# Casting all tiles of the first feed-forward straight into their SBUF slots, the first eight for two blocks

## The edit

Before, ten feed-forward tiles of block 0 and both of the output projection were cast into their slots and stored; the other six (2, 3, 6, 4, 5, 7) were cast from DRAM to DRAM in one stage (wy) early on, and loaded as images in block 0 and after. Now all 16 are cast into their slots in block 0. The first eight in order (TWICE: 2, 3, 6, 4, 5, 7, 10, 8) aren't stored there; they are cast into their slots from float32 once more in block 1 and stored then. Their loads in blocks 2 and 3 wait for those stores.

```diff
--- before.py
+++ after.py
@@ -80,8 +80,8 @@
     MRING += [("f", _k - 1, 0)] + _m[:1] + [("f", _k - 1, 1)] + _m[1:]
 
 
-FIRST_CASTS = [0, 1] + ff_tiles(0)
-DIRECT = [("f", 0, j) for j in FIRST_CASTS[:2] + FIRST_CASTS[8:]]
+TWICE = ff_tiles(0)[:8]
+DIRECT = [("f", 0, j) for j in [0, 1] + ff_tiles(0)] + [("f", 1, j) for j in TWICE]
 PLACE = {t: ("fr", i) for i, t in enumerate(FRING)}
 PLACE.update({t: ("mr", i) for i, t in enumerate(MRING)})
 PLACE.update({loaded: PLACE[t] for t, loaded in KEPT.items()})
@@ -104,6 +104,11 @@
 def cast_in(tile):
 
     return KEPT.get(tile, tile)[:2] == ("m", 0) or tile in DIRECT
+
+
+def stored(tile):
+
+    return cast_in(tile) and not (tile[:2] == ("f", 0) and tile[2] in TWICE)
 
 
 def image_of(tile):
@@ -360,8 +365,6 @@
     later(75.0, "ws", 0, ("m", 0, 1))
     later(40.0, "ln", 0, 0)
     later(90.0, "ln", 0, 1)
-    for j in FIRST_CASTS[2:8]:
-        later(41.0, "wy", 0, j)
     for s in stages:
         while todo and min(todo)[0] <= now:
             x = min(todo)
@@ -434,7 +437,7 @@
         for t in last.get(s, ()):
             if tile_after(t):
                 todo.append((now + 9.5 if tile_after(t) == ("f", 0, 0) else now if tile_after(t) in DIRECT else max(now, use[tile_after(t)] - 16.0), tile_after(t)))
-        out += [("ws", 0, t) for t in first.get(s, ()) if t in DIRECT]
+        out += [("ws", 0, t) for t in first.get(s, ()) if t in DIRECT and stored(t)]
         if s[0] == "dn" and 0 < s[1] < NSB and s[2:] in CASTS_AT:
             i = (s[1] - 1) * 8 + CASTS_AT.index(s[2:])
             if i < 23:
@@ -1761,7 +1764,7 @@
                     n, name = wcols(tile), slot_of(tile)[0]
                     if tile in DIRECT:
                         pool.wait_ge(*got(*last_use(tile_before(tile))))
-                        if cast_in(tile_before(tile)):
+                        if stored(tile_before(tile)):
                             pool.wait_ge(*at(name + "s", KEPT.get(tile_before(tile), tile_before(tile))))
                     pool.e.dma_start(out=wbuf(tile).ap(0, [[n, 8], [1, n]]), in_=wsrc(0, tile)).then_inc(*up16("c" + name, tile))
                 elif stage == "xr":
@@ -1778,10 +1781,6 @@
                     else:
                         src = xs_d.ap() if c == 4 else DAP(xp_d, gid(k, c) * 128 * 1024, [[1024, 128], [1, 1024]])
                     pool.e.dma_start(out=xin(k, c).c(0, 1024), in_=src).then_inc(*up16("xrow", k, c))
-                elif stage == "wy":
-                    j, = a
-                    pool.e.dma_start(out=DAP(wc_d, (5 + j) * 128 * WCOLS, [[WCOLS, 128], [512, 8], [1, 512]]), in_=wsrc(0, ("f", 0, j))
-                                     ).then_inc(*up16("wx%d" % (5 + j), 0))
                 elif stage == "wx":
                     i, = a
                     tile = ("m", 4, i) if i < 5 else ("f", 4, i - 5)
@@ -1859,10 +1858,10 @@
                     n, name = wcols(tile), slot_of(tile)[0]
                     before = tile_before(tile)
                     sp.wait_ge(*got(*last_use(before)))
-                    if cast_in(before):
+                    if stored(before):
                         sp.wait_ge(*at(slot_of(before)[0] + "s", KEPT.get(before, before)))
-                    t0 = (tile[0], 0, tile[2])
-                    if l or not cast_in(t0):
+                    t0 = (tile[0], int(tile[0] == "f" and tile[2] in TWICE), tile[2])
+                    if l:
                         sp.wait_ge(*at("wx%d" % (image_of(tile) % 23), l))
                     else:
                         sp.wait_ge(*at(slot_of(t0)[0] + "s", t0))
```

## What the kernel has to compute

```python
def decoder_layer(x, hist_a, s0, hist_c, p):
    ...
    mix, new_a, new_s, new_c, v_rows = token_mixers(
        x, hist_a, s0, hist_c, w_in, a_conv_w, b_gate_w2, b_gate_b, b_norm_g,
        c_conv_w, c_conv_b, c_ln_g, c_ln_b, d_ln_g, d_ln_b, d_ws, d_bs, w_out)
    x = layer_norm(ALPHA * x + mix, ln1_g, ln1_b)
    h = jnp.square(jax.nn.relu(x @ w_ff1)) @ w_ff2
    x = layer_norm(ALPHA * x + h, ln2_g, ln2_b)
    return x, new_a, new_s, new_c, v_rows
```

## Baseline

| | |
|---|---|
| time, median of 3 | 1682.85 us (1677.9 to 1685.72) |
| profiled execution | 1677.86 us, span of its slowest core 1676.3 us |
| spans of the 8 cores | 1658.5 to 1676.3 us, granted clock 0.978 to 0.983 |
| TensorE busy | 1544.4 us (92%) |
| VectorE, ScalarE, GpSimd busy | 859.1, 684.1, 162.9 us |
| chain that ended last | TensorE 71%, DMA 12%, VectorE 8% |
| DMA | 294.48 MB, mean 176 GB/s |

### Its profile

How to read it: one execution, slowest core, us unless ns; L and a number is a source line. 1 busy time by engine, 2 the same in 40 slices (tenths; PEclk the granted TensorE clock), 3 DMA queues, 4 the chain that set the end, 5 groups by cost and what they waited for, 6 DMA issues and landing times.

```text
span 1676.3 us, 29116 instructions; the slowest of 8 cores (1658.5 to 1676.3 us)
## 1 busy us (share of the span) xinstructions
PE 1544.4 (92%) x9762; PEld 793.0 (47%) x9762; DVE 859.1 (51%) x1858; ACT 684.1 (41%) x1268; POOL 162.9 (10%) x184
## 2 busy tenths in 40 slices
PE   4877999999978999999999998999999889999996
PEld 2443544544444544445455544455545445544553
DVE  4661636653664456745365363654554654365325
ACT  3353344265323545336433353335353253344233
POOL 1210101210110111110002010010000100000000
PEclk9998999999989999999999999999999999999998
DMA  9999998876968889997989446434732563424332
GB/s 174 212 164 210 188 231 207 185 204 217 194 142 140 211 254 196 219 169 229 207 205 179 123 166 246 167 107 151 277 127 77 158 226 106 164 101 160 119 125 88
DMA packets 104113, 294.48 MB, mean 176 GB/s; under 512 B 17154, under 2 KB 67842, under 8 KB 80130
## 3 DMA queue, kind: packets, MB, share of 16 engines
q1 hardware_dynamic: 48546, 236.20, 42.4%
q0 software_dynamic: 54720, 56.14, 26.5%
q10 hardware_dynamic: 704, 0.29, 0.1%
HBM read 311.28 MB, written 68.62 MB: 227 GB/s over the span
## 4 chain that ended last, share of the span: by engine, by line
PE 71%; DMA 12%; DVE 8%; issue 5%; ACT 2%; another core or an unknown queue 1%; SPq 1%; POOL 1%; DVEq 0%; ACTq 0%; POOLq 0%
PE pst L873 40%; PE pst L1164 24%; DMA s_fr<-w_in 3%; DVE s_acc L1424 2%; PE pst L1096 2%; DMA wc<-w_ff 2%; DMA s_acc<-x 2%; DMA wc<-s_mr 1%; DMA wc<-s_fr 1%; DMA s_fr<-w_ff 1%; DMA s_fr<-wc 1%; DMA s_mr<-wc 1%; PE pst L1145 1%; SPq L1838 0%
## 5 line engine op out<-in xcount | busy, mean ns | idle before, releaser
L873 PE MATMUL pst<-s_xbF,s_fr 128*128 128x512 bf16 (+1 forms) x2560 | 510.0, 352 | 6.7 <-ACT s_sring L1383 4.7
L1164 PE MATMUL pst<-s_fr,s_hbuf 128*128 128x512 bf16 x2176 | 504.6, 382 | 3.8 <-DMA s_fr<-w_ff 1.2
L873 PEld LDWEIGHTS pst<-s_xbF,s_fr 128*128 128x128 bf16 x2560 | 230.1, 99 | 245.7 <-issue 22.8
L1383 ACT ACTIVATE s_sring<-pst 128x512 f32<-128x512 f32 x320 | 169.6, 533 | 421.0 <-PE pst L873 352.6
L1164 PEld LDWEIGHTS pst<-s_fr,s_hbuf 128*128 128x128 bf16 x2176 | 208.9, 98 | 240.3 <-issue 16.9
L873 PE MATMUL pst<-s_xbM,s_mr 128*128 128x512 bf16 (+1 forms) x1200 | 239.4, 348 | 15.2 <-DMA s_mr<-wc 7.2
L1748 DVE SCALAR_TENSOR_TENSOR s_acc<-s_acc,pst 128x512 f32<-128x512 f32 x204 | 138.4, 685 | 177.0 <-PE pst L1164 176.8
L873 PEld LDWEIGHTS pst<-s_xbM,s_mr 128*128 128x128 bf16 x1200 | 107.4, 98 | 129.0 <-issue 23.4
L1741 DVE TENSOR_TENSOR s_hbuf<-s_sring 128x512 bf16<-128x512 f32 x120 | 73.3, 611 | 163.3 <-ACT s_sring L1383 163.2
L1386 ACT ACTIVATE s_hbuf<-s_sring 128x512 bf16<-128x512 f32 x200 | 113.1, 566 | 19.0 <-ACT s_sring L1383 0.8
L1820 POOL TENSOR_TENSOR s_fst<-s_fst,s_cNH 128x1 f32<-128x1 f32 x68 | 55.4, 815 | 672.0 <-DVE s_fst L1417 672.0
(11 more groups left out here) (203 smaller groups left out, 1250.1 us busy)
## 6 DMA issues: line engine op xcount, KB each, us to landing
s_fr<-wc SPq DMA_DIRECT2D x118, 1024.0 KB, 7.3
s_mr<-wc SPq DMA_DIRECT2D x41, 1024.0 KB, 8.9
wc<-w_ff POOLq DMA_DIRECT2D x22, 1024.0 KB, 35.2
wc<-s_fr SPq DMA_DIRECT2D x15, 1024.0 KB, 9.8
s_fr<-w_ff POOLq DMA_DIRECT2D x10, 1024.0 KB, 13.8
x<-s_acc SPq DMA_DIRECT2D x17, 512.0 KB, 3.7
s_acc<-x SPq DMA_DIRECT2D x17, 512.0 KB, 8.8
s_acc<-xp SPq DMA_DIRECT2D x16, 512.0 KB, 10.0
```

The source lines that it names most:

```text
L873: ins = pe.e.matmul(out, lhsT, rhs, start=start and i == 0, stop=stop and i == len(pieces) - 1, **kw)
L1164: ins = pe.e.matmul(b.c(0, 512), hidden(k, q, hc, c * 128, 128), w.c(hc * 512, 512), start=hc == 0, stop=hc == 7)
L1383: act.e.activation(r.c(0, tn), bank("up", k, q, hc, t).c(0, tn), AF.Relu).then_inc(*free("up", k, q, hc, t))
```

## Timing with the edit

The kernel now needs 1.1% more time.

The changed kernel takes 1700.61 us (median of 4 runs, 1695.78 to 1706.18), and the kernel before 1684.28 us on the same chip: a ratio of 1.011, with a 95% interval of 1.0083 to 1.0136. It is slower by 1.1%, where 1676 us was forecast.

A forecast was written before the change was run, and what follows sets the result against it. TensorE was taken as busy nearly everywhere, so only stretches where it starves could give time. 1682.85 us, less 10 for the early stretch, plus 3 for the second block, gave 1676 us, range 1662 to 1690.

The forecast's parts named there:

- The allowance for block 1: Second block (block 1): eight casts into slots and eight stores in place of loads were taken to cost 3 us.
- The strongest way to the other side: Second block: casts queue behind 35.2 us ones, TensorE runs dry, early gain is eaten: 1694 us; slower by over 0.5%: 0.22.
- The early gain: From 100 to 150 us: removing six casts to DRAM and their image loads was to save 10 us.
- The wait for the mixer tile: From 100 to 150 us: TensorE's 7.2 us wait, of 15.2 us idle, was counted whole as gain.
- The 2.75 us for the clock: From 100 to 150 us: half of the at most 5.5 us that TensorE's low granted clock costs, counted as gain.

## Looking back

### Why the prediction was wrong

The main cause of the measured loss is DMA work put into a stretch that had no room for it. In block 1, eight tiles that had been loaded as images are cast again from float32 and stored. By an estimate that adds 65 to 74 us of work for all sixteen DMA engines, where about 40 us of 150 were free, and from 350 to 500 us the engines are busy for 0.95 to 1.09 of the time. With the recast left out altogether the kernel took 1676.51 us (0.9971 of the old one); with the recast put alone into the old kernel it took 1.8% longer than the old one (interval 1.0% to 2.5%; median 1713.93 us). With these transfers cut to one eighth of their bytes, and every wait and its order kept, the two slow stretches of block 1 take 58.2 and 43.3 us, as before the change (58.6 and 42.9), instead of 73.8 and 51.5.

How much of the loss goes by full DMA engines, and how much by SyncE, which waits in order for each long cast ahead of its store (52.4 us between 340 and 430 us on core 2, against 7.5 us before), stays open: shorter transfers cure both. With the casts kept, and their stores and SyncE's waits moved out of block 1, the first of these two stretches took 66.8 us, against 59.7 us without any recast and 73.8 us in the changed kernel. So the casts cost something without SyncE's waits too.

Point by point:

- **The allowance for block 1 was the step that failed.** The forecast took 3 us for eight casts and eight stores in place of eight loads. It measured 15.2 + 8.5 = 23.7 us in two stretches of block 1. The forecast took 13.8 us for a cast to land; these eight landed after a median of 28.5 us on core 2. With the stores moved to block 0 and the casts kept the kernel took 1690.34 us, 0.52% above the old one, where the full change is 1.1% above it: the stores, with SyncE's waits ahead of them, are some 10 us, and the casts the other 14 us above the 1676.51 us without recasts. The figures were in reach: in the profile before, the queues' shares give a plain transfer 3.0 us of all engines per megabyte and the cast queue 0.265 x 1676.3 / 56.14 = 7.9 us, and the windows from 350 to 500 us showed shares of 0.78, 0.69 and 0.73. Work that is added was compared with how long one transfer takes to land, and not with the free share of the engines.
- **Where the loss would show was foreseen only in part.** The forecast named the last of the eight casts, behind casts of the second layer's weights. That wait exists (49.19 us from issue to landing on core 6, 8.4 us of TensorE's time), but on only three of eight cores. The larger waits are on transfers that the change doesn't touch (core 2): residual rows that land in 14.2 to 17.7 us instead of 7.4 to 10.1, mixer tiles in 17.7 and 18.1 instead of 10.9 and 13.9, and a 32 KB store in 12.5 instead of 1.8, which ScalarE has to await and which costs TensorE 3.6 to 9.1 us on each core. The forecast also left out that SyncE waits for each new cast ahead of its store: one mixer tile was issued 13.2 us later, right behind such a wait. By the Trainium skill, "DMA: Bandwidth & Descriptors", section "Issuing engines are not separate DMA queues", transfers of all issuing engines run on the same sixteen DMA engines and interleave there; the 32 KB store, issued by SyncE, agrees: beside the casts issued by GpSimd and their stores it took 12.5 us, and 1.5 to 3.5 us on the eight cores with these at an eighth of their bytes.
- **The strongest way to the other side was close in size and wrong in its mechanism.** It gave 1694 us by a queue of casts in which TensorE runs dry. TensorE's wait for the last cast into a slot was 2.2 to 8.4 us, on three of eight cores. Moving the second layer's casts behind the slot casts did bring the end of the slow stretches forward by 10 us, but the kernel took 1724.23 us, since TensorE then waited 18.9 to 32.9 us for the x rows of a later block, issued behind those casts. A milder move took 1719.61 us. The same page of the Trainium skill, section "SWDGE vs HWDGE vs iDMA", says that only one queue is allocated for DMAs issued from GpSimd, and that a cast can only be issued there; the trace agrees as far as it goes: the profile has one software queue, q0, with 56.14 MB before and 64.53 MB after.
- **The early gain was right in its mechanism and too large in its size.** The wait for the mixer tile was 7.2 us on the core that was read, and it is gone on every core. But it was over 5 us on four of the eight cores only (0, 2, 4 and 7), and 0.8 to 1.6 us or absent on the others, so the median core reaches block 1's first normalisation 3.0 us earlier after the change and 4.3 us earlier without the recast; core 6, which hadn't waited, reaches it 5.3 us later after the change. The 2.75 us for the clock didn't come: the granted clock from 100 to 150 us went from 0.87 to 0.90, but from 50 to 100 us it fell from 0.97 to 0.86, on core 2. With only the casts of block 0 changed the whole is 0.9971 of before (0.9936 to 1.0005): about 5 us where 10 were forecast, and not clear of nothing.

### What to carry to other kernels

Price a transfer that a change adds by the time for which it holds the DMA engines (share of the queue x span / MB), and compare the sum with the free DMA share of the very windows in which it runs; the time from issue to landing in a quiet stretch says nothing about that. When the engines are full, the first to suffer are small transfers that something waits for, and they can belong to no line of the diff. Before the order of a queue is blamed, cut the transfers' bytes and keep every wait: if the loss stays, it is the order. If it goes, as here, it was the length of the transfers, and whether that works through full engines or through waits in order for them needs a second run that removes only those waits.

### What the runs showed of the hardware

- A 32 KB store landed in 1.8 us with the DMA engines at 0.73 (before, core 2, 441 to 484 us), and in 12.5 us with them at 0.99 (after, core 2, 450 to 502 us). On the eight cores it took 1.7 to 3.3 us before and 6.9 to 12.5 us after.
- Busy DMA engines aren't bytes moved: 0.78 of the time gave 280 GB/s with mostly plain transfers, and 1.09 gave 252 GB/s with casts among them (350 to 400 us, core 2). Per delivered megabyte the queue with the casts held the engines for 7.9 us and the plain one for 3.0 us.
- On that queue the x rows of 256 KB landed after 48.7 to 60.1 us when three casts had been issued in the 10 us ahead of them (second layer's casts moved back, core 2), against 18.1 to 23.9 us with one cast ahead of them in the changed kernel.
